# Decode layer: B and C of the samples reach all partitions through DRAM instead of through identity products

**Trace summary.** How to read it: one execution, slowest core, us unless ns; L and a number is a source line. 1 busy time by engine, 2 the same in 40 slices (tenths; PEclk the granted TensorE clock), 3 DMA queues, 4 the chain that set the end, 5 groups by cost and what they waited for, 6 DMA issues and landing times.

```text
span 1496.8 us, 28722 instructions
## 1 busy us (share of the span) xinstructions
PE 1403.4 (94%) x11570; PEld 1306.8 (87%) x11570; DVE 860.8 (58%) x1713; ACT 567.9 (38%) x1162; POOL 608.0 (41%) x753
## 2 busy tenths in 40 slices
PE   4999999999999999999999999899579999999994
PEld 4998898988989889898989777799569999999994
DVE  6487878878788787878875443233442222222226
ACT  3344544544444444454544212222233222323221
POOL 4452352443525343352523222344344445444541
PEclk9999999999999999999999999799779999999997
DMA  4223222323233233222245899242113233323231
GB/s 159 85 80 90 80 90 72 103 75 91 75 98 93 71 91 101 77 87 90 74 124 158 264 339 337 77 142 86 42 43 98 87 98 89 97 89 94 87 99 58
DMA packets 109589, 160.47 MB, mean 107 GB/s; under 512 B 16497, under 2 KB 83569, under 8 KB 109457
## 3 DMA queue, kind: packets, MB, share of 16 engines
q1 hardware_dynamic: 54864, 127.32, 27.1%
q10 hardware_dynamic: 54592, 31.33, 7.2%
HBM read 145.87 MB, written 12.74 MB: 106 GB/s over the span
## 4 chain that ended last, share of the span: by engine, by line
PE 66%; DVE 15%; SPq 4%; ACT 4%; issue 2%; DMA 1%; POOL 1%; DVEq 0%; POOLq 0%; ACTq 0%
PE lin L521 52%; SPq L398 3%; PE lin L728 2%; PE Pb L683 1%; PE Pb L554 1%; PE lin L624 1%; DVE arena L1496 1%; DVE arena L1659 1%; DVE ysum L1662 1%; ACT arena L1144 1%; PE Pb L667 1%; DVE sm L1581 1%; PE Pb L676 1%; DMA w_stage<-in_wall 1%; DVE arena L1589 1%
## 5 line engine op out<-in xcount | busy, mean ns | idle before, releaser
L469 POOL TENSOR_TENSOR w_lo<-w_stage,w_hi 128x256 fp32r<-128x256 f32 x736 | 587.2, 829 | 831.1 <-ACT w_hi L939 831.1
L521 PE MATMUL lin<-act_hi,w_hi 128*128 128x260 f32 x1760 | 369.3, 292 | 16.7 <-DVEq L1661 4.3
L521 PE MATMUL lin<-act_lo,w_hi 128*128 128x260 f32 x1760 | 359.2, 286 | 0.0
L521 PEld LDWEIGHTS lin<-act_hi,w_hi 128*128 128x128 f32 x1760 | 276.2, 193 | 32.2 <-issue 21.3
L521 PEld LDWEIGHTS lin<-act_lo,w_hi 128*128 128x128 f32 x1760 | 277.3, 193 | 0.0
L939 ACT ACTIVATE w_hi<-w_stage 128x1024 fp32r<-128x1024 f32 x184 | 193.5, 1052 | 204.5 <-PE lin L521 152.8
L521 PE MATMUL lin<-act_hi,w_lo 128*128 128x260 f32 x1760 | 235.6, 287 | 0.0
L521 PEld LDWEIGHTS lin<-act_hi,w_lo 128*128 128x128 f32 x1760 | 221.7, 191 | 0.4 <-issue 0.4
L521 PE MATMUL lin<-mid_hi,w_hi 128*128 128x260 f32 x1024 | 210.3, 287 | 2.0 <-issue 2.0
L521 PE MATMUL lin<-mid_lo,w_hi 128*128 128x260 f32 x1024 | 207.4, 284 | 0.0
L521 PEld LDWEIGHTS lin<-mid_hi,w_hi 128*128 128x128 f32 x1024 | 160.5, 191 | 3.6 <-issue 3.2
(11 more groups left out here) (259 smaller groups left out, 1868.3 us busy)
## 6 DMA issues: line engine op xcount, KB each, us to landing
w_stage<-in_wall SPq DMA_DIRECT2D x184, 512.0 KB, 3.6
arena<-in_cache ACTq DMA_DIRECT2D x80, 144.0 KB, 4.3
arena<-in_state ACTq DMA_DIRECT2D x16, 512.0 KB, 5.5
out_stateT<-arena ACTq DMA_DIRECT2D x16, 512.0 KB, 4.1
o_attn<-in_cache SPq DMA_DIRECT2D x64, 128.0 KB, 3.8
arena<-in_cache SPq DMA_DIRECT2D x64, 128.0 KB, 4.2
arena<-in_cache SPq DMA_DIRECT2D x48, 144.0 KB, 3.9
arena<-in_xT SPq DMA_DIRECT2D x8, 520.0 KB, 5.4
```

Of the source, the lines that this page charges most:

```text
L469: low = pool.tensor_tensor(w_lo[:, slot, part], w_stage[:, slot, part], w_hi[:, slot, part].bitcast(F32), ALU.subtract)
L521: mm = pe.matmul(lin[:, pl.slot, hf, 0:HALF], w[:, ch.slot, off:off + P], r[:, hf * HALF:(hf + 1) * HALF], start=(k == 0 and p == 0), stop ...
```

**Old kernel.**

| what | value |
|---|---|
| time, median of 3 runs | 1499.13 us (1494.08 to 1499.55) |
| the profiled execution, its own time | 1498.6 us |
| its span in the profile | 1496.8 us |
| busy: TensorE, VectorE, ScalarE, GpSimd | 94%, 58%, 38%, 41% |
| chain that ended last | TensorE 66%, VectorE 15%, the sync engine's queue 4%, ScalarE 4% |
| from issue to landing, median: weight chunk of 512 KB, states in of 512 KB | 3.6 us, 5.5 us |
| from issue to landing, median: history in (64 KB), convolution rows out (70 KB) | 2.3 us, 3.9 us |
| ScalarE, group of 384 us: scaling of the states ends | 384.53 + 4.79 us |

**Computes.**

```python
# per sample b, group g, heads h of the group (state: 64 x 128 for each head)
dec   = exp(dt * a)                                   # one factor per head
state = state * dec + (x * dt)[:, None] * B[None, :]  # B: 128 columns of the group
y     = sum(state * C[None, :], axis=-1) + d_skip * x # C: 128 columns of the group
...
merged = sigmoid(gate_a) * (A @ w_br_attn) + sigmoid(gate_b) * (B_ssm @ w_br_ssm)
```

**Patch.** B and C of the 8 samples are copied into a small tile (128 x 8 each), written to a DRAM tensor, and read back by a transfer that gives every partition all 1024 values; VectorE then multiplies from SBUF instead of from PSUM, with a stride of 8 elements. The identity products and their PSUM slots are gone. B and C of group i are sent at the end of `group(i)`, from ScalarE's queue; the read-back of each waits for its write to land. In the first group the states are updated after the scan's front instead of before it. The second gate of the fifth row (`ga7`) becomes a projection at the end of the last group.

```diff
-STEADY_LIN = (["bB", "x0", "sA0", "x1", "bC", "sA1", "b", "sA2", "c", "sA3", "z0", "z1", "uq0", "uq1", "uk", "uv", "ql"]
+STEADY_LIN = (["x0", "sA0", "x1", "sA1", "b", "sA2", "c", "sA3", "z0", "z1", "uq0", "uq1", "uk", "uv", "ql"]
               + S_LIN)
...
-LAST_LIN = (["bB", "ga0", "sA0", "ga1", "bC", "sA1", "ga2", "sA2", "ga3", "sA3", "ga4", "ga5", "ga6"] + S_LIN)
+LAST_LIN = (["ga0", "sA0", "ga1", "sA1", "ga2", "sA2", "ga3", "sA3", "ga4", "ga5", "ga6", "ga7"] + S_LIN)
...
-ROW_GATES = [["gb0"], ["gb1"], ["gb2"], ["gb3"], ["ga7", "gb4"], ["gb5"], ["gb6"], ["gb7"]]
+ROW_GATES = [["gb0"], ["gb1"], ["gb2"], ["gb3"], ["gb4"], ["gb5"], ["gb6"], ["gb7"]]
...
 # TensorE
-                pe.wait_ge(S["xc_ready"], g * 4 + 4)
-
-                def on_all(name, k):
-                    pl = c_lin(i, name)
-                    free_slot(pl)
-                    for b in range(NB):
-                        mm = pe.matmul(lin[:, pl.slot, b // 4, (b % 4) * P:(b % 4 + 1) * P],
-                                       xc[:, k, SAMP0 + 4 * b:SAMP0 + 4 * b + 1].to_broadcast([P, P]), ident[:, :],
-                                       start=True, stop=True)
-                    mm.then_inc(S["lin_done"], 1)
-
-                on_all("bB", 2)
                 if g:
                     first_scores()
                     project(0)
+                pe.wait_ge(S["xc_ready"], g * 4 + 4)
                 for c in range(NCH):
...
                     project(c + 1, between=lambda: transposes(u))
-                    if c == 0:
-                        on_all("bC", 3)
                     values(u)
...
                     linear(c_lin(i, "ga6"), c_chunk(i, "ga6"), K8, act_rhs(), at_turn={3: spread_root})
+                    linear(c_lin(i, "ga7"), c_chunk(i, "ga7"), K8, act_rhs())
...
 # ScalarE
+                def samples_out(t):
+                    act.wait_ge(S["smp_ready"], i * 2 + t + 1)
+                    act.dma_start(o["samples"][i, t], smp[:, t, :]).then_inc(S[f"smp_out{t}"], 16)
+
+                def samples_in(t):
+                    act.wait_ge(S[f"smp_out{t}"], i * 16 + 16)
+                    if t == 0:
+                        act.wait_ge(S["st_new"], i * 2)
+                    else:
+                        act.wait_ge(S["xc_ready"], i * 4 + 4)
+                    act.dma_start((B_all, C_all(i))[t], o["samples"][i, t].rearrange("n b -> (n b)").partition_broadcast(P)
+                                  ).then_inc(S[("b_in", "c_in")[t]], 16)
...
                     scaled_state(0)
                     scaled_state(1)
+                    samples_out(0)
                 round_chunk(c_chunk(i, "SB").next())
+                if has_in:
+                    samples_in(0)
+                    samples_out(1)
+                    samples_in(1)
...
 # VectorE
+                    if has_rest and k >= 2:
+                        samples_apart(k - 2)
+
+                def samples_apart(t):
+                    dve.wait_ge(S[f"smp_out{t}"], i * 16)
+                    dve.wait_ge(S["xc_ready"], i * 4 + (3 + t if has_rest else 4))
+                    dve.tensor_copy(smp[:, t, :], xc[:, 2 + t, SAMP0:CONVW:4]).then_inc(S["smp_ready"], 1)
...
-                pl = c_lin(i, "bB")
-                bB = lin[:, pl.slot, :, :].rearrange("p a (b n) -> p (a b) n", b=4)
-                done(pl)
-                link(dve.tensor_tensor(sT[:, 0], bB, spread(dtx[:, 0, :], STATE), ALU.mult))
-                dve.tensor_tensor(sT[:, 1], bB, spread(dtx[:, 1, :], STATE), ALU.mult).then_inc(S["lin_free"], 1)
-                dve.wait_ge(S["lin_free"], pl.index + 1)
-                for t in range(2):
-                    dve.tensor_tensor(sS[:, t], sS[:, t], sT[:, t], ALU.add).then_inc(S["st_new"], 1)
-                    dve.wait_ge(S["st_new"], g * 2 + (t + 1))
+
+                def sample_states():
+                    dve.wait_ge(S["xc_ready"], g * 4 + 4)
+                    dve.wait_ge(S["st_scaled"], g * 2 + 2)
+                    link(dve.tensor_tensor(dtx[:, :, :], sdec_all[:, g, :, 0:8], xc[:, 0:2, SAMP0:CONVW:4], ALU.mult))
+                    dve.wait_ge(S["b_in"], g * 16 + 16)
+                    for t in range(2):
+                        new = sT if g else sT_first
+                        link(dve.tensor_tensor(new, B_all.rearrange("p (n b) -> p b n", b=NB), spread(dtx[:, t, :], STATE),
+                                               ALU.mult))
+                        dve.tensor_tensor(sS[:, t], sS[:, t], new, ALU.add).then_inc(S["st_new"], 1)
+                        dve.wait_ge(S["st_new"], g * 2 + (t + 1))
+
                 if g:
+                    sample_states()
                     raw_samples(0)
                     row_max(0)
 
                 def sample_y(t):
-                    pl = c_lin(i, "bC")
-                    if t == 0:
-                        dve.wait_ge(S["xc_ready"], i * 4)
-                        done(pl)
-                    bC = lin[:, pl.slot, :, :].rearrange("p a (b n) -> p (a b) n", b=4)
-                    link(dve.tensor_tensor(sC[:, :, :], bC, sS[:, t], ALU.mult))
-                    if t == 1:
-                        dve.nop().then_inc(S["lin_free"], 1)
+                    dve.wait_ge(S["c_in"], g * 16 + 16)
+                    link(dve.tensor_tensor(sC[:, :, :], C_all(g).rearrange("p (n b) -> p b n", b=NB), sS[:, t], ALU.mult))
...
                     if c == 0:
+                        if g == 0:
+                            sample_states()
                         sample_y(0)
```

More of the change, by code:

```diff
@@ L57 @@
 OA_BEFORE = [0, 2, 4, 5, 6]
-LAST_LIN = (["bB", "ga0", "sA0", "ga1", "bC", "sA1", "ga2", "sA2", "ga3", "sA3", "ga4", "ga5", "ga6"] + S_LIN)
+LAST_LIN = (["ga0", "sA0", "ga1", "sA1", "ga2", "sA2", "ga3", "sA3", "ga4", "ga5", "ga6", "ga7"] + S_LIN)
 FIRST_CH = IN_LIN + ["UQ", "UKV"]
 STEADY_CH = IN_LIN + ["UQ", "UKV", "SA", "SB"]
-LAST_CH = [f"ga{k}" for k in range(EARLY + 1)] + ["SA", "SB"]
+LAST_CH = [f"ga{k}" for k in range(KT)] + ["SA", "SB"]
 PRE_LIN = ["bcx", "misc", "q0", "q1", "q2", "kv0", "kv1"]
 PRE_CH = ["misc", "q0", "q1", "q2", "kv0", "kv1"]
-ROW_GATES = [["gb0"], ["gb1"], ["gb2"], ["gb3"], ["ga7", "gb4"], ["gb5"], ["gb6"], ["gb7"]]
+ROW_GATES = [["gb0"], ["gb1"], ["gb2"], ["gb3"], ["gb4"], ["gb5"], ["gb6"], ["gb7"]]
 GATES_BEFORE = [sum(len(names) for names in ROW_GATES[:b]) for b in range(NB + 1)]
@@ L119, in row_chunk @@
     return fixed(CH_D + GATES_BEFORE[b] + q)
-C_LIN = [FIRST_LIN, ["x0", "bB"] + STEADY_LIN[2:]] + [STEADY_LIN] * 6 + [LAST_LIN]
+C_LIN = [FIRST_LIN] + [STEADY_LIN] * 7 + [LAST_LIN]
 def c_lin(i, name):
@@ L162 @@
     hist_in conv_out raw_act conv_acc conv_tanh xc_ready qbd_hi_s q_ready k_act v_act
-    sdec_mm sdec_ready st_in0 st_in1 st_scaled st_new st_out0 st_out1 scores max_bias exp_done prob_ready
+    sdec_mm sdec_ready st_in0 st_in1 st_scaled smp_ready smp_out0 smp_out1 b_in c_in st_new st_out0 st_out1 scores max_bias exp_done prob_ready
     pt_done pt_ready pv_done o_ready a_row a_seg a_ecs a_exp y_done state_ready state_out
@@ L235, in build_layer @@
         sm = sb("sm", [P, 8])
+        smp = sb("smp", [P, 2, NB])
         sms = sb("sms", [P, 8])
@@ L270, in build_layer @@
         state = part(256)
-        sT = arena[:, at[0]:at[0] + 2048].rearrange("p (t b n) -> p t b n", t=2, b=NB)
+        sT = arena[:, at[0]:at[0] + 1024].rearrange("p (b n) -> p b n", b=NB)
         sqg = arena[:, at[0]:at[0] + 2 * T].rearrange("p (k t) -> p k t", k=2)
@@ L323, in build_layer, with C_all @@
         sqsum = part(T, "p (k t) -> p k t", k=1)
+        sT_first = o_attn[:, 6:8, :].rearrange("p k t -> p (k t)").rearrange("p (b n) -> p b n", b=NB)
+        B_all = sga_mid[:, :, :].rearrange("p k t -> p (k t)")[:, 0:NB * STATE]
+        def C_all(g):
+            a = early + 2 * T if g == GROUPS - 1 else early + 2 * T - 4 * CONVW + NB * STATE
+            return arena[:, a:a + NB * STATE]
         def sz_of(i, k):
@@ L1105, in group @@
                     act.wait_ge(S["rows_ready"], 1)
+                    for t in range(2):
+                        samples_out(t)
+                    for t in range(2):
+                        samples_in(t)
                     return
@@ L1191, in group @@
                     gate_evac(5)
-                    round_chunk(c_chunk(i, "SA"))
+                    round_chunk(c_chunk(i, "ga7"))
                 def rows_rounded(t):
@@ L1206, in group @@
                     gate_evac(6)
+                    round_chunk(c_chunk(i, "SA"))
+                    gate_evac(7)
                 round_chunk(c_chunk(i, "SB"))
@@ L1575, in group @@
                     silu(3)
+                    samples_apart(0)
+                    samples_apart(1)
                     return
@@ L1636, in group @@
                     raw_samples(0)
-                dve.wait_ge(S["xc_ready"], g * 4 + 4)
-                dve.wait_ge(S["st_scaled"], g * 2 + 2)
```

(18 more changed lines are left out.)

**Estimate beforehand.** VectorE's chain was taken to bound each group's first half, as TensorE alone would end near 1468 us. Seven groups' +8 us, the first group's gain of 3 us and the gate's +3 us made +8 us: 1507 us, range 1484 to 1521.

**After the run.** The kernel now needs 1.9% more time.

The changed kernel takes 1525.16 us (median, 1524.28 to 1532.89) against 1499.29 us: a ratio of 1.0192, 95% interval 1.0153 to 1.0232. It is slower by about 26 us, above the forecast range. The profiled execution took 1525.38 us, its span is 1523.6 us.

What follows compares the result with a forecast made beforehand.

Steps and rivals of the forecast that it cites:

- what the strided reads cost: VectorE's four products per group: 1.22 us from PSUM, may move towards the additions' 1.52 to 1.63 us; 0.8 us more.
- The forecast of slower: Whole kernel: chance 0.46 of slower, against 0.30 faster and 0.24 the same; terms sum to +8 us.
- B's arrival: Head of a group: B lands at 395.2 to 398.7, likeliest 397, 2.6 us later than the 394.35 of before.
- VectorE's chain, not TensorE's work alone, sets the first half of a group: Head groups: VectorE nearly as full as TensorE, its copy frees the PSUM slot; +1.2 us in each of seven groups.
- The prediction's way to the other side: B lands before 395, strided products stay at 1.22 us: each group keeps 2 to 3 us, about 1482 us; faster 0.30.
- The first group: First head group: it loads B early and gains about 3 us.
- The moved gate: Adds 5.9 us of TensorE to the last group; the row stage, held by transfers, gives little back: +3 us.

Runs made afterwards that it cites:

- both edits: The changed kernel with its products read with stride 1 and the first group's order restored: 1495.34 us, ratio to the kernel before 0.9980 (0.9958 to 1.0002).

**Why the prediction had the right sign and the wrong size.**

**The main cause.** The four products of each group that read B and C from SBUF with a stride of 8 fp32 elements (32 bytes) take 2.30 us each instead of the 1.22 us that they took from PSUM with stride 1. That is 4.3 us more in each group on VectorE, and TensorE waits for VectorE in the first half of a group. With the same transfers and the same waits but stride 1, the products took 1.37 to 1.45 us and the kernel 1500.07 us instead of 1525.16 us: 25 of the 26 us. That so little is left beside the stride is a balance: the first group's new order costs some 5 to 7 us (1495.34 against 1500.07 us with stride 1, 1518.45 against 1525.16 us without), and the moved gate gains 4.3 us where it is the only edit. The Trainium skill, page "SBUF — State Buffer", section "Door 1: The DMA port swizzle", says that SBUF is accessed in lines of 16 bytes, so that a stride is free up to 4 fp32 elements and each step to a new line is paid beyond. The trace agrees in direction (2.30 against about 1.4 us at 32 bytes); no run here tried these products at a stride of 4.

**The step that failed: what the strided reads cost.** The prediction allowed the four products 0.2 us more each, 0.8 us a group, by the additions of 1.52 us, which read two SBUF operands. The change made them 4.3 us a group longer. With stride 1 the products were 0.8 us a group longer than from PSUM: what the prediction priced was the move to SBUF, and that price was right. The stride came on top with 3.5 us a group, and the prediction had it at nothing. The additions have stride 1, so they could not tell; none of the rows it drew on had such a stride, and the range should have been left open there.

**The sign was in part luck.** With stride 1, which is what the prediction's prices stood for, the kernel takes 1.0014 times the time of before (1.0000 to 1.0029). The forecast of slower rested on the late arrival of B and on the moved gate too; but B was in time, and the moved gate alone made the kernel faster.

**B's arrival: the mechanism was right, the size wrong the other way.** The prediction let B come 2.6 us later than before, 7.7 us after ScalarE was free to send it. It came in time, in the group looked at 5.4 us after its write was issued: VectorE idled 0.51 us for it where it had idled 0.68 us for TensorE, and 4.2 us in all groups together. The write landed in 2.1 us and the read-back in 3.7 us (medians), and the write was issued before the scaling of the states had ended (401.96 us, against 402.53 us).

**VectorE's chain, not TensorE's work alone, sets the first half of a group: right in its outcome.** TensorE lost 31 us of identity products. With stride 1 and with the first group's updates and history transfer back in their old places, the kernel took 1495.34 us, ratio 0.998 (0.9958 to 1.0002); the moved gate alone, with the products still there, gave 0.997 (0.9957 to 0.9983). So the change from 31 us of products to reads from SBUF was worth nothing that can be measured. In the six steady groups between these two kernels 23.4 us of products went and 4.8 us were gained. TensorE's idle time took 7.8 us, and about 10 us went into matmuls at a lower granted clock, which the prediction did not have (an estimate: one minus the granted clock, added up over windows of 2 us, is 10.2 us with both edits and 0.0 us with the moved gate alone). The first and last groups gave back what the steady ones gained. Whether the idle time brought the lower clock was not tried. The prediction's way to the other side, B early and products of 1.22 us for 1482 us, came out lower than any run: with B in time and products of 1.37 to 1.45 us the two runs took 1500.07 and 1495.34 us. Products of 1.22 us throughout were not tried.

**The first group: the wrong sign.** The prediction had it gain 3 us because its B comes early. It lost 11.9 us. Its state updates were moved into the scan, between its front and its back, and TensorE waited there for 8.87 us. The history transfer, behind the samples' transfers in ScalarE's queue, held VectorE for 6.75 us ahead of that (2.13 us in the kernel before). With both put back and the stride kept, the kernel took 1518.45 us, 6.7 us less.

**The moved gate: the wrong sign.** The prediction had it cost 3 us, since the rows were held by transfers. Alone on the kernel before it gained 4.3 us (1493.65 us, ratio 0.997): the last group grew by 5.3 us, close to the 5.9 us that the prediction had, but the rows shrank by 10.9 us. The fifth row fell from 24.9 to 13.5 us, although only 5.9 us of matmuls left it. Before, that row waited 1.63 us for a rounded weight chunk and 1.64 us for VectorE's copy of the row before's output, and ran a part at half the clock (0.52); with the gate moved it had none of the three, though the stretch at half the clock (0.50) came back in the next row, which took 15.8 us. That the chunk came late because it stood behind the page transfers in its queue is argued from the order of the queue, not shown. A DMA share above 1 had been read as "TensorE's work is free here", but the row with two gates was also the one that fell behind.

**What stays open.** The last group is 3.5 us longer even with both edits than with the moved gate alone (92.3 against 88.8 us). The traces of the four kernels without identity products show a wait of 3.6 to 4.3 us there, until VectorE has freed the slot of the first gate; why that comes late was not tried. How the 6.7 us that the old order brought in the first group divide between the order of the updates and the late history was not tried either. Nor was what it costs that the round trip holds ScalarE's queue: in the group looked at ScalarE did no work for 5.14 us until its next rounding of a chunk, where before it had waited 4.53 us for TensorE.

**What to carry to other kernels.**

Before moving an operand from PSUM to SBUF, or laying it out for a cheap transfer, look at the innermost stride with which the engine on the critical chain will read it: the layout that is good for the write (one run of 8 values for each partition) can cost more at the reads than it saves: here the strided reads added 3.5 us a group to VectorE, and 3.9 us a group of TensorE's work was replaced. Price such a read by a row with the same stride, or call it unknown. And an engine that is 94% busy need not be the one to relieve: where another engine's waits at the same places are all about 1 us or less, as they were here, most of the work taken from the first can come back as its idle time and as a lower clock.

**What the runs showed of the hardware.**

Some short idle times of TensorE were followed by a lower granted clock. In the change, the wait of 1.87 us before 415.30 us is followed by about 3.4 us at half the clock (0.50, that is 1.2 instead of 2.4 GHz), by the windows of that group. After start, end and length of the window, TensorE's busy time stands first, and the granted clock third from the end:

```profile
414.00:416.00 2.00, 0.70 (x6) 0.73 (x7) 1.47 (x4) 0.43 (x3) 2.00 (x2) 1.00 0.00 0
416.00:418.00 2.00, 2.00 (x14) 2.00 (x13) 1.86 (x6) 1.06 (x5) 0.23 (x1) 0.67 0.45 74
418.00:420.00 2.00, 2.00 (x12) 2.00 (x11) 1.20 (x3) 1.46 (x5) 0.00 (x0) 0.50 0.50 197
420.00:422.00 2.00, 2.00 (x18) 2.00 (x18) 0.94 (x3) 0.96 (x2) 0.00 (x0) 0.98 0.00 0
```

So the wait cost more than its own length, as the matmuls behind it ran at half the clock for a while. Not every wait did this: with only the first group's updates and history transfer put back, no window of the steady group from 403 to 493 us is below 0.99, although TensorE waits there too (1.7 us for the same copy). The mean over the group stage is 0.96 after and 0.99 before.

Products and additions of 128 x 1024 fp32 with both operands in SBUF and stride 1 took 1.22 us in some places and 1.6 to 1.8 us in others, in the same kernel. With stride 1 in the products, all those during which GpSimd was idle took 1.22 to 1.23 us, and all those during which it worked throughout 1.64 to 1.81 us; where it worked a part of the time, both lengths occur. With the stride of 8 elements the products took 1.99 to 2.26 us beside an idle GpSimd and 2.36 to 2.52 us beside one that worked throughout. The products from PSUM took 1.22 us in either case. This is read from the traces; no run changed GpSimd's work alone.
